# A decoder layer on one core: the last expert item by token block, identity products in TensorE's pauses, stage C one piece later

### What is the reference?

```python
h = rms_norm(x, norm1_w[l]);  z = h @ w_in[l]                  # 2048 x 8192
y_ssm  = s5_branch(u, ...)                                      # state space, 64 groups of 16 channels
y_attn = diff_attention(q, k, v, ...)                           # 8 heads, two softmaxes each
x = x + (g_ssm * (y_ssm @ w_proj_ssm) + g_attn * (y_attn @ w_proj_attn)) @ w_out
h2 = rms_norm(x, norm2_w[l])
# router: top group of 4, top 2 of its 8 experts; then for each expert its tokens:
a = silu(xb @ w_gate[e]) * (xb @ w_up[e]);  y = a @ w_down[e]   # 2048 -> 512 -> 2048
x = x + scatter(y * gate)
return rms_norm(x, final_norm_w)                                # over 2048 channels of a token
```

### What was edited?

- u is copied by GpSimd in four parts, and each of four groups of transposes waits for its own part.
- Stage C starts behind piece 67 instead of 66; the constants placed relative to it (attention's turns, scores, rounds, the turns of y and o) move with it.
- The wait ahead of the first scores stands directly ahead of them, no longer one piece earlier.
- TensorE gets products of the identity with itself, whose results nobody reads: 8 ahead of the first transposes, 18 ahead of the counts of the routing, 16 ahead of the first gather.
- The last item's down product uses four PSUM banks instead of two. Its eight scatters go by token block: the four column blocks of tokens 0 to 127, then those of 128 to 255, and each token block has its own sum of squares, root, reciprocal, weights and stores.

```diff
-        C0, CS = 66, 5
+        C0, CS = 67, 5
...
-            pool.tensor_copy(up, yp.rearrange("p i (g m) -> p g i m", g=16)).then_inc(S["up_ok"], 1)
+            for q in range(4):
+                pool.tensor_copy(up[:, 4 * q:4 * q + 4], yp.rearrange("p i (g m) -> p g i m", g=16)[:, 4 * q:4 * q + 4]).then_inc(S["up_ok"], 1)
...
             def u_turn(n):
-                if n == 0:
-                    pe.wait_ge(S["up_ok"], 1)
+                pe.wait_ge(S["up_ok"], n + 1)
...
-                if r == -1:
-                    pe.wait_ge(S["a_free"], aj[0])
                 if r % 4 == 0 and 0 <= r < 24:
+                    if r == 0:
+                        pe.wait_ge(S["a_free"], aj[0])
                     scores(r // 4)
...
+            def keep_awake(bank, n):
+                for _ in range(n):
+                    pe.matmul(pb[bank][:, 0:P], ident[:], ident[:], start=True, stop=True)
...
+            keep_awake(7, 8)
             x_turn(0)
...
+            keep_awake(3, 18)
             pe.wait_ge(S["m_ok"], 1)
...
+            keep_awake(3, 16)
             pe.wait_ge(S["sel_ok"], 1)
             pe.wait_ge(S["acc_ok"], 8)
             gather()
...
+        last_pb = [pb[5], pb[6], pb[2], pb[3]]
...
             def down(n, i, loads, fresh):
...
-                if n >= 2:
+                if n >= 2 and fresh is None:
                     pe.wait_ge(S["dn_lo"], i * 4 + n - 1)
+                bank = pb[5 + n % 2] if fresh is None else last_pb[n]
...
+            def scatter(n, t, m, i):
+                pe.wait_ge(S["dn_lo"], i * 4 + n + 1)
+                if m >= 2:
+                    pe.wait_ge(S["sc_free"], i * 8 + m + SC0)
+                bank = pb[(7, 1)[m % 2]][:]
+                pe.matmul(bank, swt[:, t * P:(t + 1) * P], ys_hi[:, n], start=True, stop=False)
+                pe.matmul(bank, swt[:, t * P:(t + 1) * P], ys_lo[:, n], start=False, stop=True).then_inc(S["sc_ps"], 1)
...
+            def last_out(i, loads, fresh):
                 down(0, i, loads, fresh)
                 down(1, i, loads, fresh)
                 pe.wait_ge(S["swt_sb"], i + 1)
+                pe.wait_ge(S["sc_free"], i * 8 + 1 + SC0)
+                scatter(0, 0, 0, i)
                 down(2, i, loads, fresh)
+                scatter(1, 0, 1, i)
                 down(3, i, loads, fresh)
+                for m in range(2, 8):
+                    scatter(m % 4, m // 4, m, i)
...
+            def final_square(m):
+                t, cols = m // 4, slice(m % 4 * BLK, (m % 4 + 1) * BLK)
+                act.wait_ge(S["sc_free"], i * 8 + m + 2 + SC0)
+                act.activation(h2[:, t, cols], x_t[:, t, cols], ACT.Square, accum_out=sq8[:, t, m % 4:m % 4 + 1]).then_inc(S["fss_done"], 1)
...
-            act.wait_ge(S["frstd_ok"], 1)
+            for m in range(2, 5):
+                final_square(m)
+            final_root(0)
+            for m in range(5, 8):
+                final_square(m)
+            final_root(1)
+            act.wait_ge(S["frstd_ok"], 2)
             act.wait_ge(S["xw_ok"], 5)
-            act.activation(x_t[:, 0, 0:3 * BLK], x_t[:, 0, 0:3 * BLK], ACT.Copy, scale=ss[:, 6:7]).then_inc(S["fx_ok"], 1)
+            act.activation(x_t[:, 1, 0:2 * BLK], x_t[:, 1, 0:2 * BLK], ACT.Copy, scale=ss[:, 7:8]).then_inc(S["fx_ok"], 1)
...
+            for m in range(2, 6):
+                accumulate(m)
+            mean_square(0)
+            accumulate(6)
+            accumulate(7)
+            root(0)
             v.wait_ge(S["frstd_ok"], 1)
-            v.wait_ge(S["xw_ok"], 6)
-            head, tail = slice(0, 3 * BLK), slice(3 * BLK, D)
-            v.tensor_scalar(x_t[:, 1, head], x_t[:, 1, head], ss[:, 7:8], None, ALU.mult).then_inc(S["out_ok"], 1)
+            v.wait_ge(S["xw_ok"], 3)
+            v.tensor_scalar(x_t[:, 0, 0:3 * BLK], x_t[:, 0, 0:3 * BLK], ss[:, 6:7], None, ALU.mult).then_inc(S["out_ok"], 1)
             v.wait_ge(S["fw_in"], 16)
+            weigh(0, 3, 4)
+            mean_square(1)
+            root(1)
+            v.wait_ge(S["frstd_ok"], 2)
+            weigh(1, 2, 3)
+            weigh(1, 3, 4)
...
+            for m, (t, lo_, hi_) in enumerate(((0, 0, 3), (0, 3, 4), (1, 2, 4))):
+                sp.wait_ge(S["out_ok"], m + 1 + (m == 2))
+                sp.dma_start(out_d[:, t, lo_ * BLK:hi_ * BLK], x_t[:, t, lo_ * BLK:hi_ * BLK]).then_inc(S["out_in"], 16)
             sp.wait_ge(S["fx_ok"], 1)
-            sp.dma_start(out_d[:, 0, head], x_t[:, 0, head]).then_inc(S["out_in"], 16)
...
+            sp.dma_start(out_d[:, 1, 0:2 * BLK], x_t[:, 1, 0:2 * BLK]).then_inc(S["out_in"], 16)
```

### What does the profiler show before the change?

One profiled execution on the slowest core, in us unless ns is written; L12 is line 12 of the kernel. 1 busy time (PEld: TensorE's weight loads), 2 busy tenths in 40 slices (PEclk: granted clock), 3 DMA queues, 4 the chain that ended last, 5 costly groups with the idle time before them and its releaser, 6 DMA issues.

```text
span 1645.8 us, 23155 instructions
## 1 busy us (share of the span) xinstructions
PE 1369.5 (83%) x8499; PEld 786.5 (48%) x8500; DVE 904.9 (55%) x1777; ACT 526.2 (32%) x812; POOL 51.6 (3%) x68
## 2 busy tenths in 40 slices
PE   7999999999999999787776777767787767767675
PEld 6788887788888888322222222222222222222221
DVE  5798887378766644454443534435354534435343
ACT  6544454466553333121121212212122212112112
POOL 6000000000000010000000000000000000000001
PEclk9998999999999999799798988988899988889887
DMA  9832665655565646699999999999959999999995
GB/s 251 210 116 90 197 192 179 183 166 154 179 216 193 242 168 249 247 428 428 430 428 428 429 429 428 428 429 429 422 249 428 428 429 428 429 428 428 428 428 229
DMA packets 104383, 522.63 MB, mean 318 GB/s; under 512 B 19953, under 2 KB 24385, under 8 KB 79633
## 3 DMA queue, kind: packets, MB, share of 16 engines
q1 hardware_dynamic: 102352, 519.12, 80.3%
q0 software_dynamic: 1264, 1.83, 0.5%
q10 hardware_dynamic: 720, 1.06, 0.2%
HBM read 515.42 MB, written 2.10 MB: 314 GB/s over the span
## 4 chain that ended last, share of the span: by engine, by line
PE 56%; DMA 36%; DVE 2%; ACT 2%; issue 2%; SPq 1%; POOL 0%; PEldq 0%; DVEq 0%; ACTq 0%
DMA ring<-in_expert_w_down 33%; PE pb L1976 10%; PE pb L1634 7%; PE pb L1635 7%; PE pb L1637 6%; PE pb L1786 4%; PE pb L1787 4%; PE pb L1789 4%; PE pb L1990 3%; PE pb L1937 3%; PE pb L1991 2%; DMA r<-in_expert_w_up 2%; PE pb L1671 1%; PE pb L1680 1%; PE pb L1905 1%
## 5 line engine op out<-in xcount | busy, mean ns | idle before, releaser
L1976 PE MATMUL pb<-r,z 128*32 128x512 f32 x528 | 181.7, 802 | 131.9 <-DMA ring<-in_expert_w_down 129.7
L1491 DVE TENSOR_TENSOR ypk_r<-pb,z_r 128x512 fp32r<-128x512 f32 x128 | 88.6, 692 | 255.4 <-ACT z_r L792 255.4
L1634 PE MATMUL pb<-ring_r,ht_r 128*128 128x512 f32 x512 | 209.4, 409 | 2.8 <-ACT ring_r L528 1.5
L792 ACT ACTIVATE z_r<-pb 128x512 fp32r<-128x512 f32 x128 | 76.6, 598 | 369.6 <-PE pb L1976 369.6
L923 DVE TENSOR_TENSOR ring_r<-ring,ring_r 128x1024 fp32r<-128x1024 f32 x128 | 155.4, 1224 | 59.2 <-ACT ring_r L528 56.0
L528 ACT ACTIVATE ring_r<-ring 128x1024 fp32r<-128x1024 f32 x128 | 134.7, 1058 | 155.6 <-PE pb L1637 130.6
L1976 PE MATMUL pb<-ring,z 128*32 128x512 f32 x528 | 181.6, 802 | 0.0
L1498 DVE TENSOR_TENSOR xa<-xa,pb 128x512 f32<-128x512 f32 x256 | 164.2, 681 | 7.6 <-PE pb L1991 7.3
L1990 PE MATMUL pb<-z_r,ht_r 128*128 128x512 f32 x264 | 128.8, 488 | 30.4 <-DVE xa L1498 17.8
L1637 PE MATMUL pb<-ring_r,ht_r 128*128 128x512 f32 x512 | 138.9, 393 | 0.0
L1990 PEld LDWEIGHTS pb<-z_r,ht_r 128*128 128x128 f32 x264 | 52.9, 200 | 170.1 <-DVE xa L1498 108.9
(11 more groups left out here) (371 smaller groups left out, 1918.3 us busy)
## 6 DMA issues: line engine op xcount, KB each, us to landing
ring<-in_w_in SPq DMA_DIRECT2D x128, 512.0 KB, 3.7
s<-in_expert_w_gate SPq DMA_DIRECT2D x32, 2048.0 KB, 19.5
ring<-in_expert_w_gate SPq DMA_DIRECT2D x32, 2048.0 KB, 22.7
ring<-in_expert_w_up SPq DMA_DIRECT2D x32, 2048.0 KB, 23.8
r<-in_expert_w_up SPq DMA_DIRECT2D x32, 2048.0 KB, 27.0
r<-in_expert_w_down SPq DMA_DIRECT2D x31, 2048.0 KB, 15.8
ring<-in_expert_w_down SPq DMA_DIRECT2D x31, 2048.0 KB, 20.2
ring<-in_w_out SPq DMA_DIRECT2D x8, 2048.0 KB, 8.0
```

The source lines that it names most:

```text
L1491: v.tensor_tensor(ys_lo[:, n], pb[5 + n % 2][:], ys_hi[:, n].bitcast(F32), ALU.subtract).then_inc(S["dn_lo"], 1)
L1634: pe.matmul(pb[b0 + t][:], x_hi, w_hi[:, kk, :], start=(kt == 0), stop=False)
L1976: ins = pe.matmul(pb[5 + n % 2][32 * k:32 * k + 32, :], aTe[:, k, :], wv[:, n * BLK:(n + 1) * BLK], start=True, stop=True)
```

### How fast was the old version?

| what | value |
|---|---|
| time, median of 3 runs | 1643.71 us (1643.45 to 1647.08) |
| profiled execution, its own time | 1647.59 us |
| its span | 1645.8 us |
| TensorE busy | 1369.5 us (83%) |
| VectorE / ScalarE / GpSimd busy | 904.9 / 526.2 / 51.6 us |
| transfers | 522.63 MB, mean 318 GB/s |
| chain that ended last | TensorE 56%, DMA 36%, VectorE 2%, ScalarE 2% |

### Faster or slower?

The edit hardly moved the run time (-0.32%).

The kernel after takes 1640.38 us (median of 10 runs, 1637.2 to 1643.94); the kernel before, timed beside it, 1644.09 us (1642.43 to 1649.0). The ratio is 0.9968, interval 0.9956 to 0.998: 3.7 us between the medians, 5.3 us by the ratio, where 10 us were forecast.

What follows compares the result with a forecast made beforehand. TensorE was taken to bound the kernel to about 663 us, then routing's serial chain through VectorE, then expert-weight transfers from about 692 us. Sum: 1643.7 - 3.5 - 2.8 - 3.7 = 1633.7 us, range 1629.5 to 1638.5 us.

Steps and rivals of the forecast that it cites:

- the dense stage: Stage bound by TensorE up to about 663 us: shorter waits at stage C, u and the scores, 3.5 us faster in all.
- the identity products: Routing: TensorE's pauses filled and what follows quicker, 2.5 us; with 0.3 us at the start, 2.8 us faster.
- the tail: After the last weight: the last item's reduction and stores go by token block, 3.7 us faster.
- stage C one piece later covers the first with a piece of matmuls: Dense stage: TensorE's 2.5 us wait for the first piece of stage C is hidden behind another piece's matmuls.
- the way to a slower kernel: Low-clock products overrun pauses, dense-stage end waits about 4 us, half the tail's gain lost: 1646 us; chance of slower 0.02.
- The copy of u: Dense stage: GpSimd's copy in four parts lets the first transposes start about 1 us earlier, against a 1.3 us wait.
- The scores' wait: Dense stage: the wait ahead of attention's first scores, claimed to be worth under 0.5 us.
- The 0.8 us for what follows the gather: Routing: transposes and first projections behind the gather gain perhaps 0.8 us, beside the gather's own 1.7 us.
- The price of a product: Routing: one 128-column identity product takes about 0.23 us, so 18 take 4.2 us and 16 take 3.7 us.
- The eight at the start: Start of the kernel: eight identity products ahead of the first transposes, 0.3 us faster.
- while the second is still summed: Tail: most of the first block's megabyte leaves some 3.5 us sooner, during the second block's summing.
- The loop: From about 692 us expert-weight transfers at 428 GB/s set the pace; savings ahead of and after them move the end.

### Why the gain was half of what was forecast

The forecast was 1633.7 us, 10 us faster, from three terms: 3.5 us in the dense stage, 2.8 us from the identity products, 3.7 us in the tail. The direction was right. The kernel takes 1640.38 us against 1644.09 us, ratio 0.9968, 5.3 us faster by the ratio. The main cause: the dense stage gives nothing. With its three changes alone the kernel took 1.0011 of its time before (0.9997 to 1.0024), where 3.5 us faster would be 0.998; with the products alone 0.9975, with the tail alone 0.9987. By the ratios the three together make 4.4 us, about what the whole change measured.

**The dense stage, forecast 3.5 us faster, measured nothing or a loss.** The failed step was "stage C one piece later covers the first with a piece of matmuls". The forecast took a wait of TensorE as a gap between TensorE and a fixed moment. It is not fixed: ScalarE makes the states that stage C reads in four copies, placed at the four pieces ahead of stage C by the same constant, so they moved one piece too. The wait was 2.5 us and is 2.4 us. With stage C one piece later but these four copies left in their old place (and the turns of o too), the wait went and the stretch became 2.44 us shorter.

The same constant carried everything behind stage C along, and that was paid for at the end of the input pieces. The last turn of o now stands behind the last piece, its copy out of PSUM queues on ScalarE behind 1.27 us of gates and 1.92 us of a split of weights, VectorE idles 4.81 us for it, and TensorE then waits 2.3 us for VectorE's low half of the next weights. With the four turns of o put back by one piece that wait was gone (1638.49 us), and with stage C and all behind it put back the kernel took 1635.89 us. The intervals of these two overlap with that of the whole change, so it is the trace that shows this wait, not the times. The forecast had named this kind of wait as the way to a slower kernel, with 4 us, and left it out of the sum.

**The copy of u, forecast about 1 us, gave nothing.** The first transposes started 0.8 us earlier in the profiled execution, and piece 21 was 1.1 us nearer to piece 20. One piece later TensorE waited 1.1 us for ScalarE's copy of the earlier transposes, which is itself in the queue behind splits; the two pieces together take 8.98 us, 8.81 us before.

**The scores' wait, forecast under 0.5 us, gave 1.5 us.** The forecast named no wait behind its half microsecond. The wait that went was booked on the product of the next piece (1.31 us for ScalarE's copy of attention's turns), because it stood ahead of that piece in TensorE's order; a wait of 0.4 us at the transposes of attention's rounds is the same before and after. The gain is there whether stage C is moved or not (36.17 and 36.12 us for the stretch, 37.71 us before). Neither this wait nor the copy of u was run by itself; both readings come from the traces.

**The identity products, forecast 2.8 us, gave 4.1 us alone (1.8 to 6.4 us).** The mechanism was right for the gather: both groups fit into their pauses (4.26 us for 18, 3.79 us for 16), and the gather fell from 3.64 to 1.92 us in all five traces that have the products. The 0.8 us for what follows the gather was mis-sized, and it is no fixed sum. The first projection's sixteen products took 3.64 us before; they took 1.92 us in three of the five traces, and 3.57 and 3.62 us in the two others, where the granted clock had fallen to 0.53. In all five some 3 us with only 1 us of work for TensorE stand ahead of it. So the way from the last group of the dense stage to the loop's first weight load, 30.26 us before, is 26.6 to 26.9 us in three traces and 28.4 to 28.5 us in two: a gain of 3.4 to 3.6 us or of 1.8 to 1.9 us.

The price of a product was right by luck. The forecast took the 20 records of its row for twenty products of 64 columns in 2.34 us and doubled their time for 128 columns. But a product is two records here (the 42 products of the change add 84 records to TensorE's 8499), so those were ten products of 0.23 us each, and one of 128 columns took no longer: 36 records in 4.26 us, 0.24 us a product. The eight at the start, forecast 0.3 us, show nothing: they took 3.78 us, 0.47 us each, and piece 20 lies between 74.4 and 75.5 us with and without them.

**The tail, forecast 3.7 us, gave about 2 us.** The failed step is that the first block's store leaves 3.5 us sooner "while the second is still summed". The new tail alone is 0.9987 of before (0.9974 to 1.0). Between two executions whose last item had nearly the same clock, with the old and with the new tail, the way from the start of the down products to the first store is 16.59 and 14.66 us, so 1.9 us sooner, to the end of the last store's issue 19.7 and 18.3 us, and to the end of the span 24.3 and 22.0 us. The forecast let the two blocks run side by side, but in the new order VectorE does both. The first block's reciprocal stands behind the last two additions of the second block, 0.94 us after its root is there, and its scaling took 1.65 us where it took 1.02 us before: together the 1.6 us that the first store lacks. Then the weights of the first block (1.65 and 0.74 us) stand ahead of the second block's reduction, which starts 1.5 us after the last square. A second limit shows in the kernel after and in the three that put parts of it back, not with the tail alone: TensorE waited 1.0 to 1.8 us for the last column of down weights. No kernel with another order on VectorE was run.

**The loop** was right: from its first weight load to the issue of the last column of down weights it is 921.75 us before and 921.58 us after (920.2 to 922.2 us in all eight traces), so what is saved on either side reaches the end.

**The range** (1629.5 to 1638.5 us) left no room for a dense stage that gives nothing and a tail that gives 2 us at once. The spread of single executions was not in it either: the terms were read in one profiled execution, 3.5 us slower than its kernel's median. In that execution the sixteen pieces of stage A took 86.01 us; the same pieces took between 81.22 and 86.22 us in the other traces, whether or not the dense stage was changed. Of the 9.1 us between the two profiled executions 3.2 us come from there, though no term of the forecast rested on this stretch.

### What carries over to other kernels?

When a consumer is moved to cover a wait, look at what places its producer: if both hang on one constant, the wait moves with them, and everything else on that constant is shifted into new neighbours. Follow a moved job to the end of its queue on every engine, above all past the last piece of a loop, where in-order engines begin the next stage's work. When an end is split in two halves, look at the order on the engine that does both: here the first half's short reciprocal waited behind the second half's additions, and the second half's short reduction behind the first half's long scaling. That another order gives the rest of the forecast back was not run. And when a filled pause saves time behind it, look at several traces: the gather was fast in each, the projection behind it in three of five.

### What did the runs show of the hardware that was not expected?

- TensorE at full occupation had a clock that differs between executions of the same instructions. From 82 to 165 us the profile has it busy for 83 of 83 us in every trace, and the granted clock read 0.92 before, 0.96 after, and 0.98 with the products alone; the sixteen pieces of stage A took 86.0, 82.9 and 81.2 us in these. The Trainium skill, "TensorE: Matmul & The Clock Gate", section "What's actually happening", says that the array runs at 1.2 or 2.4 GHz by how busy it has been of late, and that the point of change varies from run to run. The traces agree on the two levels: the gather's 16 products took 3.64 us at a granted clock of 0.50 and 1.92 us at 1.00. From 82 to 165 us the busy time as the profile counts it does not tell the executions apart, and why the clock fell there stays open.
- A wait can cost more than its length. Behind stage C's wait of 2.4 us the piece that holds it took 6.9 us in four traces and 8.4 to 8.5 us in three others, where the granted clock from 246 to 262 us read 0.89 to 0.94 instead of 1.00. That is 1.5 us more for the same wait, and which of the two comes is not settled by the kernel: with the turns of o put back it was the longer, in the kernel after the shorter.
- VectorE's scaling of 128x1536 took 1.02 us before and 1.64 us after. After, GpSimd was still at its last product, from 1626.07 to 1628.59 us, when the scaling began at 1627.76 us. The Trainium skill, "SBUF — State Buffer", section "SBUF: two separate sides", says that the two engines share a pair of ports, and that when VectorE works in a two-port mode the one that starts first holds the pair for a whole instruction while the other is blocked. The lengthening of 0.62 us against an overlap of 0.83 us is in that direction and shorter than a full block; which mode VectorE was in the trace does not show, and no run here separated the two engines.
